# Key splits two pieces ahead, down products in quarters between half products, and two gates before two projections

### Which function is being tuned?

```python
x = x + 0.5 * swiglu(rms_norm(x, g_ffn1), w1_gate, w1_up, w1_down)
mixed, state = mixer(rms_norm(x, g_mix) @ w_in)      # sparse attention (top 256 keys) and a short convolution
x = x + mixed @ w_out
x = x + 0.5 * swiglu(rms_norm(x, g_ffn2), w2_gate, w2_up, w2_down)
gate = jax.nn.sigmoid(rms_norm(x, g_ple) @ w_ple_gate)
x = x + gate * (pe @ w_ple_proj)
# swiglu(h) = (silu(h @ w_gate) * (h @ w_up)) @ w_down,  D_MODEL 1024, D_FF 2816
# samples: keys and values of 8 sequences x 4096 past positions come from pages of 128 rows
# at the end: y = rms_norm(x, g_final)
```

### Which lines change?

Three things, and a fourth in `weave`. The split of a piece's keys stands two pieces ahead instead of one, at the end of a slot instead of its start, and its high parts have three buffers instead of two (some other tiles move to make room). In the feed-forward of chunks 0 and 1 a down product is no longer four quarters in a row but a quarter before each of the next four half products. In the embeddings of chunks 0 and 1 the two gates (`pg`) come first and then the two projections (`pj`). `weave` may put side work in front of down products, which it kept clear before.

```diff
 def weave(main, groups, first=0, last=None):
-    near = lambda i: any(e[0] == "d" for e in main[i + 1:i + 3])
+    near = lambda i: False
...
     def two_chunks(self, f, units):
-        out = []
+        out, downs = [], []
         for j in units:
             w = [self.weight("gu", f, j, a) for a in range(2)]
             for c in CHUNKS[0]:
-                out += self.product("gate", w[0], c, f, j)
-                out += self.product("up", w[1], c, f, j)
+                for e in self.product("gate", w[0], c, f, j) + self.product("up", w[1], c, f, j):
+                    out += downs[:1] + [e]
+                    downs = downs[1:]
                 if c == 0 and j and j % 2 == 0:
-                    out += self.down(f, j // 2 - 1, 1)
+                    downs = self.down(f, j // 2 - 1, 1)
                 if c == 1 and j % 2 == 1 and j < FT - 1:
-                    out += self.down(f, j // 2, 0)
-        return out
+                    downs = self.down(f, j // 2, 0)
+        return out + downs
...
             for c in CHUNKS[g]:
-                out += self.product("pg", w, c, m) + self.product("pj", None, c, m) + [("sq", 4, c, m)]
+                out += self.product("pg", w, c, m)
+            for c in CHUNKS[g]:
+                out += self.product("pj", None, c, m) + [("sq", 4, c, m)]
...
-                if i < 4 and (ch, i) != (15, 3):
-                    put(s, (-1, ("ks", *divmod(4 * ch + i + 1, 4))))
+                if i < 4 and 4 * ch + i < 62:
+                    put(s, (4, ("ks", *divmod(4 * ch + i + 2, 4))))
...
-        groups = [[("kl", k)] for k in range(K_RING)] + [[("ks", 0, 0)]]
+        groups = [[("kl", k)] for k in range(K_RING)] + [[("ks", 0, 0), ("ks", 0, 1)]]
...
-        end = len(first) - 4
+        end = len(first) - 2
...
-                if k > 2:
-                    act.wait_ge(s_mm, n("kq", *divmod(k - 3, 4)))
-                A(K_hi[(k - 1) % 2][:, :, :], kv_k[s], ACT.Copy).then_inc(K_hi_done, 1)
+                if k > K_RING:
+                    act.wait_ge(s_mm, n("kq", *divmod(k - 1 - K_RING, 4)))
+                A(K_hi[(k - 1) % K_RING][:, :, :], kv_k[s], ACT.Copy).then_inc(K_hi_done, 1)
```

More of the change, by code:

```diff
@@ L513, in program @@
         ik_s = at("ik_s", [128, NS], f32, P + 15360)
-        K_hi = [at("K_hi0", [128, 2, 256], f32r, P + 2048), at("K_hi1", [128, 2, 256], f32r, P + 10240)]
+        K_hi = [at("K_hi0", [128, 2, 256], f32r, P + 2048), at("K_hi1", [128, 2, 256], f32r, P + 10240), at("K_hi2", [128, 2, 256], f32r, XNA + 22528)]
         PTs = [at(f"PTs{s}", [128, 2, 128], f32, P + 6144 + 1024 * s) for s in range(2)]
@@ L534, in program @@
         rl = [at("rl_a", [128, 2, 512], f32, XNB + 27264), at("rl_b", [128, 2, 448], f32, H)]
-        hits = {2: at("hits2", [128, 384], bf16, XNA + 22528), 3: at("hits3", [128, 512], bf16, XNA + 23296),
+        hits = {2: at("hits2", [128, 384], bf16, XNA + 35712), 3: at("hits3", [128, 512], bf16, 4704),
                 6: at("hits6", [128, 896], bf16, XNB + 25088), 7: at("hits7", [128, 1024], bf16, XNB + 26880)}
@@ L559, in program @@
         mask_new = at("mask_new", [128, NS], bf16, XNA + 35584)
-        res = at("res", [128, 128], f32, XNA + 35712)
+        res = at("res", [128, 128], f32, XNA + 24576)
         diag_s = at("diag_s", [128, 4, 128], f32, XNA + 33280)
@@ L838, in keys @@
                 pool.wait_ge(K_hi_done, k)
-                g_.tensor_tensor(kv_kr[s][:, :, :], kv_k[s], K_hi[(k - 1) % 2][:, :, :].bitcast(f32), ALU.subtract).then_inc(K_ready, 1)
+                g_.tensor_tensor(kv_kr[s][:, :, :], kv_k[s], K_hi[(k - 1) % K_RING][:, :, :].bitcast(f32), ALU.subtract).then_inc(K_ready, 1)
             def mix(g):
@@ L1825, in sample_qk @@
                         pe.wait_ge(K_ready, j)
-                        k_hi, k_lo = K_hi[(j - 1) % 2][:, b, :], kv_kr[(j - 1) % K_RING][:, b, :]
+                        k_hi, k_lo = K_hi[(j - 1) % K_RING][:, b, :], kv_kr[(j - 1) % K_RING][:, b, :]
                     else:
```

### What does the profiler show before the change?

The page is one execution under the profiler, slowest core; times in us unless marked ns, Lnnn a source line. Parts: engine busy times, 40 slices in busy tenths (PEclk is TensorE's granted clock), DMA queues, the critical chain, the costliest instruction groups (busy, mean ns, idle before and its releaser), DMA issues.

```text
span 2748.0 us, 40635 instructions
## 1 busy us (share of the span) xinstructions
PE 2554.6 (93%) x15166; PEld 2233.7 (81%) x15166; DVE 1214.8 (44%) x3074; ACT 1112.5 (40%) x1833; POOL 1006.6 (37%) x527
## 2 busy tenths in 40 slices
PE   6999999999779988999989988898999999999997
PEld 6999998879657777867876887787889888878787
DVE  4232224628654344443545666565333234322344
ACT  4222223635424343345544544664443233322332
POOL 5333433324434444322542332221224354454340
PEclk9999999999889999999999999999999999999998
DMA  5323323332234454211322221111113222232222
GB/s 173 97 92 106 113 87 111 124 127 95 90 96 145 128 154 136 87 47 54 127 75 73 78 78 47 47 55 39 47 47 115 78 94 90 100 107 94 91 71 73
DMA packets 157030, 253.34 MB, mean 92 GB/s; under 512 B 15009, under 2 KB 101282, under 8 KB 156834
## 3 DMA queue, kind: packets, MB, share of 16 engines
q1 hardware_dynamic: 154144, 247.02, 27.7%
q10 hardware_dynamic: 2690, 3.72, 0.4%
HBM read 240.34 MB, written 18.73 MB: 94 GB/s over the span
## 4 chain that ended last, share of the span: by engine, by line
PE 73%; DVE 11%; ACT 7%; issue 4%; POOL 3%; DVEq 1%; DMA 1%; ACTq 0%; SPq 0%
PE ps L1594 22%; PE ps L1596 21%; PE ps L1595 21%; PE ps L1807 2%; PE ps L1863 2%; POOL w_lo L789 1%; PE ps L1793 1%; PE ps L1729 1%; DVE ps L1159 1%; ACT w_hi L890 1%; DVE ha_lo L1161 1%; POOL kv_kr L839 1%; ACT ha_hi L940 1%; DVE s_hits L1419 1%; DVE xa L1250 1%
## 5 line engine op out<-in xcount | busy, mean ns | idle before, releaser
L789 POOL TENSOR_TENSOR w_lo<-raw,w_hi 128x1024 fp32r<-128x1024 f32 x250 | 599.5, 2400 | 833.2 <-ACT w_hi L890 832.9
L1594 PE MATMUL ps<-xna_hi,w_hi 128*128 128x288 f32 x2000 | 606.6, 303 | 14.1 <-POOL xna_lo L795 7.3
L1595 PE MATMUL ps<-xna_lo,w_hi 128*128 128x288 f32 x2000 | 596.1, 298 | 0.0
L1596 PE MATMUL ps<-xna_hi,w_lo 128*128 128x288 f32 x2000 | 595.6, 298 | 0.0
L789 POOL TENSOR_TENSOR d_lo<-raw,d_hi 128x1024 fp32r<-128x1024 f32 x90 | 214.9, 2388 | 653.0 <-ACT d_hi L890 653.0
L1594 PE MATMUL ps<-xnb_hi,w_hi 128*128 128x512 f32 x1000 | 406.5, 406 | 0.0
L1594 PEld LDWEIGHTS ps<-xna_hi,w_hi 128*128 128x128 f32 x2000 | 382.6, 191 | 27.8 <-issue 17.6
L1596 PE MATMUL ps<-xnb_hi,w_lo 128*128 128x512 f32 x1000 | 394.5, 394 | 0.0
L1595 PE MATMUL ps<-xnb_lo,w_hi 128*128 128x512 f32 x1000 | 393.9, 394 | 0.0
L1595 PEld LDWEIGHTS ps<-xna_lo,w_hi 128*128 128x128 f32 x2000 | 382.4, 191 | 0.2
L1596 PEld LDWEIGHTS ps<-xna_hi,w_lo 128*128 128x128 f32 x2000 | 381.9, 191 | 0.0
(11 more groups left out here) (331 smaller groups left out, 4101.1 us busy)
## 6 DMA issues: line engine op xcount, KB each, us to landing
raw<-in_w_gu SPq DMA_DIRECT2D x176, 512.0 KB, 3.5
raw<-in_w_d SPq DMA_DIRECT2D x88, 512.0 KB, 3.5
raw<-in_w_ring SPq DMA_DIRECT2D x74, 512.0 KB, 3.5
pages<-in_vk_pages SPq DMA_DIRECT2D x256, 128.0 KB, 2.6
idx_flat<-in_idx_pages SPq DMA_DIRECT2D x256, 32.0 KB, 2.4
idxp<-idx_flat SPq DMA_DIRECT2D x8, 1024.0 KB, 6.7
x_spill<-xa SPq DMA_DIRECT2D x1, 2304.0 KB, 8.9
xa<-x_spill SPq DMA_DIRECT2D x4, 576.0 KB, 6.0
```

What stands on the lines that cost most here:

```text
L789: g_.tensor_tensor(lo[slot][:, :, :], raw[l % 2][:, :, :], hi[slot][:, :, :].bitcast(f32), ALU.subtract).then_inc(lo_done, 1)
L1594: mm(out, shi, mhi, start=first, stop=False)
L1595: mm(out, shi, mlo, start=False, stop=False)
L1596: return mm(out, slo, mhi, start=False, stop=last)
```

### What were the times without the change?

| | |
|---|---|
| median of 3 runs | 2751.53 us |
| span of the profiled execution (one launch, taken by the profiler) | 2748.0 us |
| TensorE matmul busy | 2554.6 us (93%) |
| VectorE, ScalarE, GpSimd busy | 1214.8, 1112.5, 1006.6 us |
| TensorE busy from 780 to 1130 us (samples) | 313.60 of 350 us, granted clock 0.95 |
| TensorE busy from 1480 to 2260 us (second feed-forward, chunks 0 and 1) | 733.28 of 780 us, granted clock 0.98 |
| TensorE busy from 2580 to 2748 us (embeddings and end) | 146.24 of 168 us, granted clock 0.92 |

### Did it help?

The edit saved 2.5% of the run time.

The kernel after takes 2683.97 us (median of four runs, 2675.49 to 2685.73), the kernel before beside it 2750.79 us: ratio 0.9748, 95% interval 0.9732 to 0.9763. That is 67 us faster, twice the 32 us forecast, and outside the range.

A forecast was written before the change was run, and what follows sets the result against it. The prediction took TensorE to bound the kernel, busy for 2554.6 of 2748.0 us, and counted waits removed less waits made. Sum: 2751.5 - 20 - 13 - 5 + 5, about 2719 us, range 2702 to 2742.

The forecast's parts named there:

- The samples' keys: Samples' attention: splitting keys two slots ahead removes most of TensorE's 26.9 us of waits for low parts; 20 us off.
- The foreseen price: Keys' split on ScalarE: it meets page loads sooner after their issue; such loads already ended 9 idle times, 7.6 us.
- The down quarters: Feed-forward: a half product between quarters gives VectorE twice the time for xa, where TensorE waits 22.6 us; 13 us off.
- the lag that was to come back at the prompt logits: Prompt logits, already waiting 21.3 us for VectorE: some lag removed by the down quarters returns there.
- Side work in front of downs: Search before the samples: samples begin some four quarter products (5 us) earlier, behind a search bounding TensorE; 5 us added.
- The embeddings: Embeddings: the second gate fills the first projection's 4.9 us wait for its weights' split; 5 us off.
- The forecast's price for a slower kernel: ScalarE waits for pages 64 times half a microsecond, spread downs crowd weight splits, both gains lost: 2765 us; slower 0.08.

### Why was the prediction wrong?

The direction was right (0.82 for faster), the size was not: 2719 us with a range from 2702 to 2742 was forecast, 2684 us was measured. The main cause of the outcome is not the term that was put first, and it is the step that failed: the down quarters together with the places freed for side work (it may now stand in front of down products) were put at 8 us (13 off, 5 on) and make 55 of the 67 us (that edit alone: 2696.7 us beside 2752.2 us). The reordered gates make 12 (2740.2 us alone). These two add up to 2684 us without the keys, and the kernel without the keys' part took 2686.5 us beside 2681.8 us for the whole.

- **"The samples' keys: 20 us off."** The step was that a piece's split comes late because it starts only one slot ahead. Right for this part alone and wrong beside the others. Alone it took 23.5 us off. The mechanism was right: TensorE's waits for the low parts fell from 26.9 to 0.8 us, and it was the earlier start that did it; a third buffer with the old start gave nothing (ratio 1.0008), the earlier start with two buffers gave all (2728.4 us). The foreseen price came in part: ScalarE stood 59.3 us for pages instead of 7.6, and 10.3 us of new waits of TensorE, for logits and transposes, appeared. Two of them can be followed back to a late page, the longest (3.3 us) cannot, and in the whole change, where ScalarE stands as long for pages (57.0 us), only 1.8 us for copies and 2.2 us for exponentials of ScalarE are left. But the waits for the low parts had a second cure in the same change: with more room between the pieces they fell to 8.6 us with no split moved. Two cures of one wait were counted as if there were one, and the keys are worth about 5 us in the whole, within the uncertainty. (A slot lasted 5.1 us, 346.8 us over 68 logits, and not about 4; nothing hangs on it.)
- **"The down quarters: 13 us off."** The step was that TensorE waits 22.6 us for VectorE to add down products to xa, and that a half product between the quarters gives it twice the time. The mechanism was right, the size was the largest error: about 37 us on top of the freed places (2733.8 us with the places freed, 2696.7 with the quarters added; each against its own runs of the kernel before, 39 us; the former's runs spread over 16 us, so this split is good to some microseconds). In the profiled executions the quarters took 13.5 us off the first feed-forward, which the freed places alone left as it was (473.8 us beside 473.1), and 19.9 us off the second. Three things were missed. First, the freed places make more of these waits: with them alone the matmuls waited 35.3 us for xa instead of 22.6, and with the quarters added 13.4 us, so part of the 37 us undoes a cost of the other part. Second, the term was read from the matmuls' waits. The profile counts such a wait only after the modelled end of the matmul before it, and the weight loads' waits for the same additions were longer: 32.7 us, 45.7 us with the freed places, and 15.9 us with the quarters. In the first feed-forward, at a granted clock of 1.00 before and after, the matmuls' waits for xa fell by 6.8 us (9.0 to 2.2), the weight loads' by 11.3 us (14.5 to 3.2), and the stage by 13.2 us. Third, the lag that was to come back at the prompt logits did not: their waits for VectorE fell from 21.3 to 17.3 us.
- **"Side work in front of downs: 5 us more."** The step was that the samples begin earlier and wait longer for their first keys. The cost exists, 9.9 us in the search with this alone, but at another place: the wait at the first keys stayed (10.8 and 11.2 us), while TensorE's waits for VectorE to add chunk 2's down products rose from 5.6 to 14.0 us. What the step left out is the gain: the samples bring 117 groups of side work, the old rule left 109 places for them, and five times two pieces followed each other with nothing between; without the rule there are 129 places and no such pair. Freed, the samples' stage fell by 27.9 us (in that kernel's quickest execution), and the net is 17 us off instead of 5 on.
- **"The embeddings: 5 us off."** The step was that the second gate fills the first projection's wait of 4.9 us for its weights' split. The wait went, and 12 us came: in the profile of the gates alone the last stage fell by 10.4 us (153.2 to 142.8), of which 6.7 were idle time of TensorE and 3.7 busy time.
- **No term for the clock.** The sum took waits only. Some of TensorE's idle stretches were followed by stretches at the lower of its two levels (1.2 instead of 2.4 GHz): after the wait in the embeddings the granted clock stood at 0.58 and 0.57 in two stretches of 6 us, and at 1.00 when that wait was gone. The Trainium skill describes this in the page "TensorE: Matmul & The Clock Gate", section "HAM oscillation — how this bites in real kernels": a long enough wait between matmuls puts the array back to half its clock, so that the work behind it starts slow; the trace agrees with these numbers. In the samples' stage the clock rose from 0.95 to 0.99, and busy time fell by 14 us for nearly the same matmuls (1748 and 1754 in the records). It did not rise with the keys alone (0.95), where 10.3 us of other waits stood in place of those removed: behind the longest, 3.3 us, the clock was 0.50 for 8 us. Freeing the places alone raised it to 0.99.

The forecast's price for a slower kernel, 2765 us, is also less than its own 64 times half a microsecond on 2751.5 us (2783.5 us); that path did not come about.

Not settled: whether the keys' 5 us beside the rest are real, how the 17 us of the places and the 37 us of the quarters divide to better than a few microseconds, and what the quarters are worth without the freed places, which was not run.

### What carries over to other kernels?

When a change holds several cures, ask of each wait how many of them reach it: parts that act on one stretch do not add, and the cheapest (here one line that frees places for side work) may leave little for the others. Read short waits of TensorE at its weight loads as well as at its matmuls, and add to an idle stretch the work that follows it at the lower clock. A rule that keeps side work away from a critical operation is to be judged by the number of places that it leaves: once there are fewer places than groups, it makes collisions of its own. Here the rule also spared the critical operation some waits, and spreading that operation was the better protection.

### What did the runs show of the hardware?

Runs of one program differ by up to 16 us, more than the smaller parts of this change are worth, and the granted clock differs with them: the whole change ran in 2676.04 us at a mean granted clock of 0.979 and in 2689.62 us at 0.974 on one chip; with the places freed alone, 2725.81 us at 0.978 and 2741.57 us at 0.969. The kernel before, whose clock stayed between 0.970 and 0.972 in the runs beside that one, ran between 2747.83 and 2754.05 us. So two profiles of one kernel can differ by some 10 us in one stretch: the first one of the whole change is of its quickest execution (2675.49 us), the second of its slowest (2689.62 us), and in the second the stretch from the first spill to the second took 854.1 us (459.2 to 1313.3) instead of 843.6 us (459.9 to 1303.5). What sets the clock's course in a run was not tried.
